# An attention step of a two-layer decoder trunk: the gated MLP's value group behind the scores, its activation one step later

**Profile.** The page is one execution under the profiler, slowest core; times in us unless marked ns, Lnnn a source line. Parts: engine busy times, 40 slices in busy tenths (PEclk is TensorE's granted clock), DMA queues, the critical chain, the costliest instruction groups (busy, mean ns, idle before and its releaser), DMA issues.

```text
span 3387.0 us, 59988 instructions; the slowest of 8 cores (3378.5 to 3387.0 us)
## 1 busy us (share of the span) xinstructions
PE 3085.8 (91%) x22372; PEld 1897.5 (56%) x22372; DVE 1758.1 (52%) x4090; ACT 905.2 (27%) x1927; POOL 149.0 (4%) x285
## 2 busy tenths in 40 slices
PE   2378989788999999999999788899999999999997
PEld 1244545445666666666666444466666666666664
DVE  0655552336455555555544673724755555555546
ACT  2246461015111111111112473720511111111114
POOL 0000000000000000000000000000000000000000
PEclk7588989789999999999999898999999999999998
DMA  9963527755756546555655531044363433333424
GB/s 228 162 117 63 105 40 158 158 105 97 136 108 125 112 97 128 104 116 106 124 98 112 123 69 31 14 113 100 66 113 75 75 76 75 76 75 75 75 54 111
DMA packets 58185, 338.51 MB, mean 100 GB/s; under 512 B 5512, under 2 KB 18984, under 8 KB 22192
## 3 DMA queue, kind: packets, MB, share of 16 engines
q0 software_dynamic: 40208, 286.64, 46.2%
q1 hardware_dynamic: 17696, 48.05, 4.8%
HBM read 603.94 MB, written 19.43 MB: 184 GB/s over the span
## 4 chain that ended last, share of the span: by engine, by line
PE 83%; DMA 6%; ACT 4%; issue 3%; DVE 3%; another core or an unknown queue 0%; DVEq 0%; POOL 0%; ACTq 0%; POOLq 0%
PE P L1581 20%; PE P L1593 19%; PE P L1544 16%; PE P L1285 7%; DMA ring<-w_all 5%; PE P L854 5%; PE P L1325 4%; PE P L1565 3%; PE P L689 2%; PE P L721 2%; PE P L274 1%; DVE st L1127 1%; ACT L913 1%; PE P L338 1%; PE P L1341 1%
## 5 line engine op out<-in xcount | busy, mean ns | idle before, releaser
L1253 DVE SCALAR_TENSOR_TENSOR xT<-P,modT,xT 128x386 f32<-128x386 f32 (+5 forms) x1152 | 682.8, 595 | 591.7 <-PE P L1544 374.6
L1637 ACT ACTIVATE c<-P,table_s 128x386 f32<-128x386 f32 (+3 forms) x264 | 172.3, 654 | 1171.5 <-PE P L1581 1171.1
L1581 PE MATMUL P<-hT,ring 128*128 128x345 bf16 (+2 forms) x2448 | 402.6, 320 | 4.7 <-DMA ring<-w_all 4.7
L1593 PE MATMUL P<-hT,ring 128*128 128x343 bf16 (+2 forms) x2448 | 394.1, 315 | 0.0
L1544 PE MATMUL P<-gT,ring 128*128 128x386 bf16 (+2 forms) x1920 | 337.9, 318 | 0.0
L1686 DVE TENSOR_TENSOR gT<-c,P 128x386 bf16<-128x386 f32 (+2 forms) x264 | 140.9, 534 | 370.8 <-PE P L1593 336.6
L1581 PEld LDWEIGHTS P<-hT,ring 128*128 128x128 bf16 x2448 | 240.5, 99 | 141.7 <-issue 9.6
L1593 PEld LDWEIGHTS P<-hT,ring 128*128 128x128 bf16 x2448 | 238.7, 97 | 133.5
L1581 PE MATMUL P<-hT,far 128*128 128x388 bf16 (+2 forms) x1776 | 298.7, 322 | 0.0
L1593 PE MATMUL P<-hT,far 128*128 128x386 bf16 (+2 forms) x1776 | 297.3, 321 | 0.0
L1544 PE MATMUL P<-gT,far 128*128 128x386 bf16 (+2 forms) x1536 | 267.3, 316 | 0.0
(11 more groups left out here) (201 smaller groups left out, 3238.1 us busy)
## 6 DMA issues: line engine op xcount, KB each, us to landing
ring<-w_all POOLq DMA_DIRECT2D x203, 1024.0 KB, 11.6
far<-w_all POOLq DMA_DIRECT2D x53, 1024.0 KB, 9.2
away<-w_all POOLq DMA_DIRECT2D x16, 1024.0 KB, 8.9
xT<-x SPq DMA_DIRECT2D x4, 2320.0 KB, 44.9
y<-xT SPq DMA_DIRECT2D x8, 686.0 KB, 4.2
x_keep<-xT SPq DMA_DIRECT2D x2, 2509.0 KB, 18.5
xT<-x SPq DMA_DIRECT2D x1, 4060.0 KB, 25.6
xT<-x_keep SPq DMA_DIRECT2D x1, 3605.0 KB, 23.2
```

Source lines behind the costliest of these rows:

```text
L1253: ins = dve.scalar_tensor_tensor(out=xT[:, m, xc(a):xc(a) + p], in0=bank[b][:, 0:p], scalar=modT[:, l, gate + m, 0:1], in1=xT[:, m, xc(a): ...
L1581: ins = pe.matmul(bank[b][:, 0:z - a + 2], v[:, k, :], hT[:, k, hc(a) - 2:hc(z)], start=(k == 0), stop=(k == NCH - 1))
L1593: ins = pe.matmul(bank[b][:, 0:z - a], v[:, 16 + k, :], hT[:, k, hc(a):hc(z)], start=(k == 0), stop=(k == NCH - 1))
L1637: act.activation(out=ring_c(fc, ti)[:, 0:p], in_=bank[b][:, 0:p], func=AF.Identity, bias=tab("cb", l * 44 + fc, l * 44 + fc + 1), scale=ta ...
```

**Starting point.**

- median time of the kernel before: 3390.62 us (3387.18 to 3665.45)
- the profiled execution's own time: 3388.16 us
- its span, the slowest core (core 0): 3387.0 us
- spans of all cores: 3378.5 to 3387.0 us
- mean granted TensorE clock, each core: 0.948 to 0.952
- TensorE (PE) busy: 3085.8 us, 91% of the span
- VectorE (DVE) busy: 1758.1 us, 52%
- ScalarE (ACT) busy: 905.2 us, 27%

**Task.**

```python
h = rms_norm(x, g1) * (1 + sc1) + sh1
z = h @ w_in                      # columns: q 1024 | k 256 | v 256 | gu 1024 | gv 1024
q, k, v, gu, gv = jnp.split(z, ...)
q = rope(q.reshape(B, T, N_HEADS, HEAD_DIM), pos)...
k = rope(k.reshape(B, T, N_KV_HEADS, HEAD_DIM), pos)
attn, k_state, v_state = swa_prompt(q, k, v, sinks)     # window of 128 keys and self, per-head sinks
u = jax.nn.gelu(gu)
gvn = rms_norm(jax.nn.gelu(gv), gm_gain)                # the value group of the gated MLP
gm = chunk_spatial_gate(u, gvn, gm_ws, gm_bs)           # u * (W_s v + b) by chunks of 128
mix = jnp.concatenate([attn.astype(x.dtype), gm], axis=-1) @ w_out
x = x + gt1 * mix
```

**Patch.**

`pe_gv(p, t - 3)` moves on TensorE from its place between the values and the transposes of the probabilities to the end of the step, behind the scores. On ScalarE the gelu moves behind the copy `act_pT` and handles group `t-4` in place of `t-3`; on VectorE the sum of squares handles group `t-4` too. Both loops run one step longer, so that the last group is reached. What is computed, the number of instructions and the banks' rule stay the same; which claim meets which bank follows from the new order.

```diff
--- before.py
+++ after.py
@@ -880,14 +880,14 @@
                         pe_qtr(p, t - 2)
                     if 0 <= t - 4 < nq:
                         pe_values(p, t - 4)
-                    if 0 <= t - 3 < NG:
-                        pe_gv(p, t - 3)
                     if 0 <= t - 3 < nq:
                         pe_ptr(p, t - 3)
                     if ada and 1 <= t <= 8:
                         pe_ada(0, ada[8 * p + t - 1][2])
                     if 0 <= t - 2 < nq:
                         pe_scores(p, t - 2)
+                    if 0 <= t - 3 < NG:
+                        pe_gv(p, t - 3)
             around[0] = 8
 
 
@@ -1000,17 +1000,17 @@
                         act_kv(p, t)
                     if t >= 1:
                         act_kT(p, t - 1)
-                for t in range(nq + 4):
+                for t in range(nq + 5):
                     if 0 <= t - 3 < nq:
                         act_exp(p, t - 3)
                     if 0 <= t - 2 < nq:
                         act_qT(p, t - 2)
                     if 0 <= t - 4 < nq:
                         act_o(p, t - 4)
-                    if 0 <= t - 3 < NG:
-                        act_gelu(p, t - 3)
                     if 0 <= t - 3 < nq:
                         act_pT(p, t - 3)
+                    if 0 <= t - 4 < NG:
+                        act_gelu(p, t - 4)
 
 
         def dve_rope(key, src, dst, nh, R, ri):
@@ -1202,8 +1202,8 @@
                         dve_pT(p, t - 3)
                     if ada and 1 <= t <= 8:
                         dve_ada(0, ada[8 * p + t - 1][2])
-                    if 0 <= t - 3 < NG:
-                        dve_gv(p, t - 3)
+                    if 0 <= t - 4 < NG:
+                        dve_gv(p, t - 4)
 
 
         def pool_side():
```

**After the run.** The edit cost 2.0% of the run time.

The changed kernel took 3455.29 us (median), the kernel before 3387.3 us beside it. The ratio is 1.0197 with a 95% interval of 1.0182 to 1.0211: it is 2.0% slower, where 3393 us were forecast. In some executions the cores of one die have a lower granted clock and take longer; the ratios compare executions without that, and where a trace has it, steps are read on the cores of the other die.

The account below looks back on a forecast made before the run. The prediction took TensorE as nearly full in the attention passes. Longer full steps, +31 us, against savings of some -28 us gave about +3 us, 0.1%: 3393 us, range 3374 to 3418.

Parts of the forecast that it names:

- The wait in a full step: Scores wait for the gelu, 3.5 us from the transposes' start; second-layer steps grow about 1.5 us, first-layer 1.2, together +31 us.
- The clock: In full steps the new pauses lower TensorE's granted clock; named as a way to be slower, without a size.
- The ends and the first step of a pass: Savings near each pass's end and in the first step with a value group, together some -28 us.
- two long waits: Near each pass's end, TensorE's waits for the exponentials go, with a slow value group behind them; 4.5 us saved a pass.
- the small block's copy: At each pass's end the last value groups cover this copy, saving 2.1 us a pass.
- the first step: The first step with a value group saves about 0.4 us.
- half clock: Near each pass's end, value groups behind the long waits run at half clock, 5.30 against 3.6 us.

**Why the prediction was wrong.**

The forecast was 3393 us with a range of 3374 to 3418; measured were 3455.29 us, 2.0% over before. The wait that costs was named rightly. Every term of the sum came out worse than forecast, and one effect, the lower clock behind the wait, stood in it with nothing. In what follows a full step is one with a `q` projection and four scores' banks, 22 of them in the four passes.

**The main cause.** ScalarE's gelu of the value group ends too late in the step. Six PSUM banks go round, and with the value group as the last claim of a step, the first pair of scores of the next step gets its bank. It must wait for the gelu, which stands behind ScalarE's copy of the transposed probabilities. Of PE's waits, that of the scores for the gelu grew from 5.7 to 59.7 us. Moving this gelu alone, to directly behind the exponentials, with everything else of the change kept, gave 0.9961 of the kernel before (0.9942 to 0.9981), against 1.0184 (1.0159 to 1.0208) for the unaltered change on the same chip. So the late gelu is the loss, and the new order on TensorE costs nothing on balance: the value group's wait for the exponentials (35.7 us) went, and the transposes of the probabilities wait for their normalisation instead, 26.4 us after against 2.4 before.

**The wait in a full step: right in kind, about a fifth too small.** The forecast reckoned 3.5 us from the start of the transposes to the scores and 1.5 us more for a full step of the second layer, 1.2 in the first, together +31 us. The trace after shows 3.85 us: the copy starts 0.77 us behind the transposes, 0.6 was counted, and the scores start 0.14 us behind the gelu's end. Where the clock stayed high, a second-layer step took 13.27 us against 11.43 before, 1.84 more, and a first-layer step 13.37 against 11.76, 1.61 more. PE's idle time in the 22 full steps rose by 39.8 us. The table load in this chain took 1.28 us, and the gelu followed it at once (load at 2191.40, gelu at 2192.70). The Trainium skill, page "ScalarE: Activation LUTs", section "What ACT_TABLE_LOAD costs", gives about 1283 ns for the load, which this trace confirms, and some 1380 ns of drain beside it, which it doesn't show: the copy before the load began at 2190.36 and took 1.02 us, so it ended 0.02 us before the load.

**The clock: left out of the sum, and the step that failed most.** The forecast named a lower clock only in half a sentence, as a way to be worse. The full steps ran at a granted clock of 1.00 before, where PE's pauses in a step were 0.3 to 0.9 us. With one pause in each step, of 1.9 to 2.1 us in the first layer (2.8 in the last full step) and 2.4 to 2.8 us in the second, the clock was 0.89 to 0.91, and the same products took 28.5 us longer on core 0. Two successive pauses on core 0 after the change show how it goes; the value group (L854) is 16 products each time:

```profile
2204.44 0.39 PE L775 MATMUL P<-KT,qT 64*128 64x256 bf16 x4 [2.78 <-ACT Gall L989]
...
2206.07 3.62 PE L854 MATMUL P<-ring,hT 128*128 128x512 bf16 x16
...
2217.91 0.61 PE L775 MATMUL P<-KT,qT 64*128 64x256 bf16 x4 [2.72 <-ACT Gall L989]
...
2220.79 5.21 PE L854 MATMUL P<-ring,hT 128*128 128x512 bf16 x16
```

Behind the first, the group ran at the 2.4 GHz level; behind the second, most of it ran at the 1.2 GHz level (the stretch from 2217.9 to 2226.0 had a granted clock of 0.62), and full steps of 13.3 us became 14.8 to 16.3 where this happened. The Trainium skill, page "TensorE: Matmul & The Clock Gate", section "What's actually happening", says that the throttled state is the default and that activity releases it. The trace agrees on the release: behind the second pause the clock was 0.50 from 2217.9 to 2220.8, and with PE busy throughout it was back at the high level within the group; that the low level is the default no run here shows. When the pauses were filled with products that nobody reads, the full steps ran at 0.96 to 0.98 and took 299.7 to 301.0 us on four cores, against 325.6 to 328.1 us for the unaltered change on the same chip, though PE computed more. The whole spans of cores 0 to 3 were 18.6 us shorter in the mean. The ratios of the whole kernels (1.0168, 1.0088 to 1.0248, and 1.0184, 1.0159 to 1.0208) don't tell the two apart; the cost of the clock, some 25 to 28 us, is read from the steps. Not all of it comes behind the gelu: with the gelu alone moved, the products of the full steps still took 6.4 us longer than before, mostly in the first full step of each pass, which follows a wait of the transposes of 2.9 to 3.5 us.

**The ends and the first step of a pass: about a fifth of the forecast saving, and only in one of three places.** The forecast took 4.5 us off each pass for two long waits that the value group would cover, 2.1 for the small block's copy and 0.4 for the first step, -28 us in all. On core 0 the three stretches together gave -5.3 us.

The last two intervals between scores fell by 11.9 us over four passes. The value groups in them became faster, as counted on: 3.6 to 4.0 us in seven of eight cases and 5.2 in one, 5.3 to 6.5 before. But the waits shrank and did not go. PE was idle for 25.9 us in these intervals, 33.1 before, because the transposes now waited for the normalisation and the scores for the gelu. With the gelu alone moved to directly behind the exponentials these intervals took 88.8 us, 19.2 less than before, about the 18 us of the forecast; so the late gelu accounts for the rest of this saving. The forecast put the slower groups at half clock; their 5.3 us lie between the 3.6 us of the high level and twice that, so only part of each group ran at the low one.

From the small block's scores to the end of the last value group the four passes took 84.2 us in place of 78.7. Both pauses there went, 3.6 us a pass, but with the group behind the scores one more value group of at least 3.6 us falls into this stretch, and the products ran at a clock of 0.77 to 0.79, 0.83 before. The first interval between scores saved nothing, 44.9 us in place of 43.8 over four passes: where the value group stood, the transposes wait 3.1 to 3.5 us, in three of the four passes for the normalisation.

**The sum.** On core 0, whole: +39.8 us idle and +28.5 us of slower products in the full steps, -5.3 us at the ends and in the first step, -12.9 us in stretches that the change does not touch, +50.1 us. The forecast set +31 against -28 and called the difference nothing. It missed by 8.8 us on the wait, by 28.5 on the clock and by 22.7 on the savings. The slowest core, core 5, took 27.5 us more than core 0 after the change. Of that 10 us fell in the full steps of its first pass (99.1 us against 89.1 us). Why its clock was lower there was not settled.

**A second path.** With the scores kept off the value group's bank the kernel was at 1.004 of before (0.997 to 1.0111), and steps in the second layer were 12.2 us, 11.4 before. In its timeline VectorE's sum of squares waits for the late gelu too (1.05 us), and the next block's maxima stand behind it; that this makes the 0.8 us was not tried by itself. The forecast had no term for this; in the change as made it lies behind the larger wait for the bank.

**What to carry to other kernels.**

When a group of work moves between engines' steps, follow the buffers that are handed out in turn: list the claims of one step, go back by the number of buffers from each, and ask when the reader of that content ends. Place the reader (here the gelu) where its engine stands idle waiting for something else, not merely one step later. Where TensorE has run at the full clock with pauses below a microsecond, a new pause of 2 to 3 us in each step has to be priced twice, as idle time and as slower products behind it: here 39.8 and 28.5 us. And where a group of work is taken away ahead of an instruction, ask what that instruction will wait for next: here the transposes waited 26.4 us for the normalisation, where the group had waited 35.7 us for the exponentials.

**What the runs showed of the hardware that was not expected.**

Pauses of the same length did not always lower the clock: behind one of 2.78 us the 16 products of the value group took 3.62 us, behind another of 2.78 us 4.09 us, behind one of 2.72 us 5.21 us.

Two cores of one die ran a whole stretch at a third speed after the change, while the others of that die did not; 4.38 us for 16 products is neither the 3.62 us of the high level nor twice that. In the first layer, first pass, `q`'s 16 products on core 5:

```profile
245.38 4.38 PE L721 MATMUL P<-ring,hT 128*128 128x512 bf16 x16
```

and at about the same time on core 6:

```profile
250.92 3.62 PE L721 MATMUL P<-ring,hT 128*128 128x512 bf16 x16
```

Core 4 had 4.38 us as well, core 7 3.62 us. The granted clock over core 5's products, 245.4 to 249.5 us, was 0.81. With the pauses filled with products that nobody reads, core 4 still took 15.1 to 15.5 us for a first-layer step, 13.4 on core 7. What sets this speed was not tried.
